# The memory output projection and the FFN norm by quarters of 288 frames in pairs of rows, on one Trainium2 core

## The chip, the cores and the metric

The kernel runs on one core of a Trainium2 chip (trn2). The metric is the device time of one execution in microseconds (us). The kernel before was run three times: median 1674.61 us, lowest 1671.82, highest 1675.45. One further execution was recorded by the hardware profiler; durations below are from that one.

## What is computed

One inference step of a one-layer streaming encoder, for 1024 prompt frames and 8 × 16 sample frames (1152 frames in all, D_MODEL = 1024). The part that matters here, cut from the reference:

```python
def rmsnorm(x, g):
    y = xf * lax.rsqrt(jnp.mean(xf * xf, axis=-1, keepdims=True) + EPS)
    return (y * g.astype(jnp.float32)).astype(x.dtype)

def memory_attend(x, mem_k, mem_v, g, w_q, w_o):
    q = (rmsnorm(x, g) @ w_q).reshape(B, T, MEM_HEADS, MEM_HD)
    s = jnp.einsum('bqhd,bkhd->bhqk', q, mem_k.astype(q.dtype)).astype(jnp.float32) * MEM_SCALE
    p = jax.nn.softmax(s, axis=-1).astype(x.dtype)
    o = jnp.einsum('bhqk,bkhd->bqhd', p, mem_v.astype(x.dtype)).reshape(B, T, MEM_HEADS * MEM_HD)
    return o @ w_o
...
    x = x + mixed @ p['w_out']
    x = x + memory_attend(x, mem_k, mem_v, p['g_mem_q'], p['w_mem_q'], p['w_mem_o'])
    y, conv_new = conv_ffn(x, conv0, p['g_ffn'], p['w_ffn_up'], p['w_ffn_conv'], p['b_ffn_conv'], p['w_ffn_down'])
    x = x + y
```

`conv_ffn` begins with `rmsnorm(x, g) @ w_up`. The change touches `o @ w_o` (the memory output projection), the sum `x + memory_attend(...)`, and the norm at the head of `conv_ffn`.

## The kernel before

The program is written out by hand: each engine has its own list of instructions, in the order of the program text, and waits on semaphores. Nothing reorders an engine's list.

The residual `x` lies in SBUF as [128 partitions, 8 rows, 1152 frames]; a **row** is one block of 128 of the 1024 model dimensions, a **quarter** 288 frames, a **half** 576. A matmul that should be precise is made as three float32r products, hi·hi, lo·hi and hi·lo (`split_products`, L2675), from a rounded part `hi` and a rest `lo` of each operand.

**Turns.** Memory attention runs as `for n in range(N_MEM + 3)` on PE, ACT and DVE (N_MEM = 12 tiles of frames: 8 of 128 prompt frames, `NTILE`, and 4 of sample frames). In turn n PE makes the scores of tile n (L3279 for the sample tiles), then, from turn 8 on, one chunk of the output projection, then turns the sample tiles' outputs (L3302), multiplies probabilities by values for tile n−2 (L3335, L3293), and transposes the probabilities of tile n−1 (L3348). DVE, in its turn n, takes the row maximum (L2438), copies half of the transposed probabilities out of PSUM (`m_probT`, L2450; ACT copies the other half, L1681), inverts the sums (L2460), normalises (`m_prob`, L2463), makes the low part `om_lo` of an output tile (L2385, after ACT's `om_hi`, L1685), and adds one projection chunk to the residual (`memory_residual`, L2396). The turns end with turn 14.

**The output projection.** `memory_output(d)` (L3260) makes one chunk: one row by one quarter, 12 matmuls of 288 columns, into one of six PSUM banks (`MO_BANKS`). It waits for the weights (`w_split`), for the attention output of that quarter (`om_split`) and, if the bank was used by an earlier chunk, for the DVE add that emptied it (`g_evac`). There are 32 chunks: all 8 rows of the first half, then of the second (`MO_CHUNKS`). `MO_EARLY` = 7 of them run within turns 8 to 14, alternating between banks 1 and 3; the others follow the turns:

```python
MO_EARLY = 7
MO_BANKS = [(1, 3)[d % 2] for d in range(MO_EARLY)] + [0] + [(2, 4, 0, 3, 1, 5)[d % 6] for d in range(N_MO - 8)]
MO_SUMS = 17
```

The weights of two rows form a pair (slot). Two pairs lie in `w_hi`/`w_lo` at a time, so two of the four are loaded and split a second time for the second half (`load_again`, ACT `round_output_weights` L1730, POOL `split_again` L1220). SP loads the residual rows back by pairs (L1040): rows 0 to 3 after the eighth tile's scores, rows 6, 7 and 4, 5 later.

**The norm.** Per half p: ACT squares each finished row (`square_half`), DVE adds the squares up (`add_square`, L2399, one [128 x 576] add for each of 7), PE sums over the partitions with a matmul against ones (`half_sums`, L3357), ACT takes the root, DVE inverts it (`half_inverse`), PE spreads the result over the partitions (`half_spread`, L3366), DVE multiplies row by row with the gain (`scale_rows`, L2414, 8 of [128 x 576] per half). Half 0's sums and spread stand behind chunks 17 and 18; those of half 1 stand within the first unit of the FFN, behind its products (1, 0) and (2, 0).

**The FFN's first unit.** The up-projection is made by seven products for each half p (`up_product`, L3399, 12 matmuls each), whose operands are sums and differences of the scaled rows (`combine`, L2426), each rounded by ACT and split by DVE (`split_part`, L2431, into `c0`, `c1`, `xq`). In the first unit they are made in the order `FIRST_ORDER`: half 0's seven, then half 1's. In the meantime POOL and ACT prepare the up-projection's weights. From the second unit on the stage repeats. The finished residual rows also go back to memory (`x_mid`, `store_x`), 8 transfers of 576 KB.

Of the kernel before, what the change touches and what calls it, by code (L numbers as in the profile page):

```python
# [154 lines left out]
HF = T // 2  # L155
QF = T // 4

W_END = W_MO + 6
# [6 lines left out]
MO_LAST = {3: 0, 7: 1, 19: 2, 23: 3, 27: 4, 31: 5}  # L165
MO_SLOT = [0] * 4 + [1] * 4 + [2] * 4 + [3] * 4 + [2] * 4 + [3] * 4 + [4] * 4 + [5] * 4
MO_BANKS = [(1, 3)[d % 2] for d in range(MO_EARLY)] + [0] + [(2, 4, 0, 3, 1, 5)[d % 6] for d in range(N_MO - 8)]
MO_SUMS = 17
# [7 lines left out]
def mo_bank_before(d):  # L176

    return max((n for n in range(d) if MO_BANKS[n] == MO_BANKS[d]), default=None)


def mo_last_in(b):

    return max(n for n in range(N_MO) if MO_BANKS[n] == b)


PART_HI = ((0, 1, 2, 3, 4, 5, 6), (0, 1, 4, 2, 5, 3, 6))
PART_LO = ((0, 1, 2, 3, 4, 5, 6), (0, 1, 2, 4, 3, 5, 6))
# [10 lines left out]
def half_rows(p):  # L198

    return [m for pair in (MO_ROWS if p == 0 else MO_ROWS[2:] + MO_ROWS[:2]) for m in pair]  # L200


SCALE_AFTER = {18: (0, 1), 19: (2, 3), 20: (4, 5), 21: (6, 7)}
ADD_AFTER = {20: 1, 22: 2, 24: 3, 26: 4, 28: 5, 30: 6}
SPLIT_IN_MO = {22: 0, 23: 1, 26: 2, 29: 3, 30: 4}
SUM_IN_MO = {24: (0,), 25: (1,), 27: (2,), 28: (3,)}
# [7 lines left out]
Q_Y = Q_FFN + 2  # L214
# [179 lines left out]
def build(nc, io):  # L394
    ctx = ExitStack()
    with ctx:
# [187 lines left out]
        m_probT = Region(off_b + 14 * ROW, 2 * ROW)("m_probT", [P, 4, 512])  # L584

        qm_pair = Region(off_b + 16 * ROW, 2 * ROW)("qm_pair", [P, DB // 2, 2, GH, 2 * DS])
        r = Region(off_a, off_b - off_a)
        mk_c = r("mk_c", [P, DB // 2, 2, GH, MEM])
        mv_c = r("mv_c", [P, DB // 2, 2, 2, GH * P])
        m_max = r("m_max", [P, 2, GH])  # L590
# [27 lines left out]
        stat = [Region(off_a if p == 0 else at_rstd, 6912)(f"stat{p}", [P, 3, HF]) for p in range(2)]  # L618
        half_root = Region(at_rstd + 6912, 64)("half_root", [P, 2, 6])
# [21 lines left out]
        bank += [ctx.enter_context(nc.psum_tensor(f"bank{i}", [P, 512], F32))[:] for i in range(4, 6)]  # L641
        pair = ctx.enter_context(nc.psum_tensor("pair", [P, 1024], F32))
        bank += [pair[:, 0:512], pair[:, 512:1024]]
        spread_half = pair[:].rearrange("p (h n) -> p h n", h=2)[:, :, 0:QF]
# [98 lines left out]
        def half_of(p):  # L743
            return slice(HF * p, HF * p + HF)
# [9 lines left out]
        def act_hi_of(i, p):  # L754

            if p == 0:
                return c0[:, 2 * i]
            return (c1[:, 0], c1[:, 2], c1[:, 5], xq[:, 0:4, 0], c1[:, 4], c1[:, 7], xq[:, 0:4, 1])[i]

        def act_lo_of(i, p):  # L760

            if p == 0:
                return c0[:, 2 * i + 1]
            return (c1[:, 1], c1[:, 3], c1[:, 6], xq[:, 0:4, 2], xq[:, 0:4, 3], xq[:, 4:8, 2], xq[:, 4:8, 3])[i]
# [10 lines left out]
        def half_square(p, j):  # L775

            return stat[p][:, 0] if j == 0 else stat[p][:, 1 + j % 2]
# [94 lines left out]
        def _(sp):  # L872
# [143 lines left out]
            stream(W_OUT + 4, W_MO + 2)  # L1016
# [5 lines left out]
            for n in (2, 3):  # L1022
                load_again(W_MO + n, W_MO + MO_ROWS[n][0] // 2)

            sp.wait_ge(w_used, W_MO)

            for p in range(DB // 2):
# [3 lines left out]
            for k in range(2):  # L1031
                sp.wait_ge(xb_out[k], 16 * KB // 2)


            for n, through, count in ((0, ms_ready, NTILE), (1, qm_pair_ready, 1), (3, ms_ready, N_MEM),
                                      (2, m_turned, DB // 2)):
                if n == 0:
                    sp.wait_ge(qm_pair_ready, 1)
                sp.wait_ge(through, count)
                sp.dma_start(x[:, 2 * n:2 * n + 2], io["x_mid"][:, 2 * n:2 * n + 2]).then_inc(x_in_again[n], 16)  # L1040
                if n == 1:
                    load_again(W_MO + 4, W_MO)

            def store_x(d):

                p, first = d // (N_MO // 2), MO_CHUNKS[d][0] - 1
                sp.wait_ge(g_evac, G_MO + d + 1)
                sp.dma_start(io["x_mid"][:, first:first + 2, half_of(p)], x[:, first:first + 2, half_of(p)]).then_inc(x_out[p], 16)
# [19 lines left out]
            sp.dma_start(conv0[:], io["conv0"]).then_inc(conv_moved, 16)  # L1068
            sp.wait_ge(mt_done, 2 * N_MEM)
            load_up(0, W_FFN, 0)  # L1070
            load_again(W_MO + 5, W_MO + 1)
            for d in range(3, N_MO, 4):
                store_x(d)
# [62 lines left out]
        def _(pool):  # L1136
# [58 lines left out]

            def up_low(u, i):
# [33 lines left out]
            split_again(W_MO + 4)  # L1230
            split_again(W_MO + 5)
# [63 lines left out]
        def _(act):  # L1295
# [386 lines left out]

            def round_output(c):
# [3 lines left out]
            for n in range(N_MEM + 3):  # L1687
# [2001 lines left out]
```

## Time and profile before

| | before |
|---|---|
| runs, median (lowest to highest) | 1674.61 us (1671.82 to 1675.45) |
| profiled execution, its own time | 1671.71 us |
| profiled execution, span on the core | 1669.9 us |
| granted TensorE clock, mean | 0.992 |
| PE busy | 1625.0 us (97%) |
| DVE busy | 1171.4 us (70%) |
| ACT busy | 675.1 us (40%) |
| POOL busy | 471.2 us (28%) |

The span is that of the instructions; the execution's own time has 1.8 us more around it. PE is busy through nearly all of the program, so time is lost or won where PE stands still or runs at a lower clock. The stretch that the change touches runs from 784.27 us (turn 8) to 904.66 us (the start of the FFN's second unit), counted from the start of the span.

### The profile page before, as it was taken

To read this page: it belongs to the slowest core of one execution; us is meant where nothing else is said; L and a number is where in the kernel's file an instruction comes from. 1 tells how busy PE (TensorE), PEld (TensorE's weight loads), DVE (VectorE), ACT (ScalarE), POOL (GpSimd) and SP (SyncE) were. 2 spreads that over 40 slices of the span, in tenths; PEclk is the share of its full clock that TensorE was granted. 3 is DMA by queue.
4 is the path that set the end of the run, shared out by engine and by line. 5 is a ranking of instruction groups with operands and counts; after the bars stand their busy time and mean duration, and the time that the engine had idled before them with its cause. 6 is when DMAs were issued, how large, how long until landed. Compare 5 with 4: busy or idle time off the path is not lost.

```text
span 1669.9 us, 29448 instructions
## 1 busy us (share of the span) xinstructions
PE 1625.0 (97%) x11153; PEld 1500.0 (90%) x11153; DVE 1171.4 (70%) x1602; ACT 675.1 (40%) x1283; POOL 471.2 (28%) x246
## 2 busy tenths in 40 slices
PE   9999999999999999999987999999999999999998
PEld 8999889776667799998887999999999999999987
DVE  7583577896666755437588888888888867766765
ACT  7320122586566542106344555555555542011022
POOL 2683142000000214331424333332223322433332
PEclk9999999999999999999989999999999999999999
DMA  5322110320222314316412122222222236223213
GB/s 211 99 82 83 63 62 37 111 85 16 75 90 70 115 56 152 122 38 271 173 59 69 61 79 79 79 79 78 64 65 67 79 115 230 84 78 107 88 54 114
DMA packets 71236, 155.93 MB, mean 93 GB/s; under 512 B 29680, under 2 KB 32976, under 8 KB 68336
## 3 DMA queue, kind: packets, MB, share of 16 engines
q1 hardware_dynamic: 68848, 145.33, 25.5%
q10 hardware_dynamic: 2304, 9.44, 1.7%
q8 instruction: 58, 0.95, 0.2%
q14 instruction: 26, 0.21, 0.0%
HBM read 119.61 MB, written 32.86 MB: 91 GB/s over the span
## 4 chain that ended last, share of the span: by engine, by line
PE 89%; DVE 5%; issue 2%; ACT 2%; POOL 1%; DMA 1%; SPq 0%; DVEq 0%; ACTq 0%; POOLq 0%
PE scores L2675 21%; PE scores L3399 20%; PE bank L2675 10%; PE bank L3399 8%; PE pair L2675 7%; PE scores L2981 3%; PE bank L3041 3%; PE pair L3065 2%; PE scores L2771 2%; PE scores L2693 1%; DVE kbuf L2203 1%; PE pair L3335 1%; PE pair L2684 1%; PE scores L3004 1%; PE pair L3099 1%
## 5 line engine op out<-in xcount | busy, mean ns | idle before, releaser
L3399 PE MATMUL scores<-c,up_w 128*128 128x288 f32 x2464 | 364.4, 297 | 10.0 <-DVE c L2431 3.2
L3399 PEld LDWEIGHTS scores<-c,up_w 128*128 128x128 f32 x2464 | 343.5, 190 | 11.8 <-issue 8.7
L1142 POOL TENSOR_TENSOR w_hi<-w_raw,zero 128x1024 fp32r<-128x1024 f32 x32 | 64.0, 2001 | 578.7 <-DVE prob L2219 262.2
L2675 PE MATMUL scores<-s_hi,w_down 128*128 128x384 f32 (+2 forms) x484 | 132.8, 334 | 0.0
L1876 ACT ACTIVATE s_hi<-s_raw 128x1152 fp32r<-128x1152 f32 x22 | 24.3, 1157 | 178.5 <-DMA s_raw<-s_mid 178.5
L2675 PEld LDWEIGHTS scores<-s_hi,w_down 128*128 128x128 f32 x484 | 88.1, 188 | 0.6
L1272 POOL TENSOR_TENSOR w_down<-down_raw,zero 128x1024 fp32r<-128x1024 f32 x20 | 37.9, 1894 | 175.4 <-PE scores L2675 80.2
L1145 POOL TENSOR_TENSOR w_lo<-w_raw,w_hi 128x1024 fp32r<-128x1024 f32 x32 | 86.6, 2707 | 2.5
L2675 PE MATMUL scores<-act_hi,w_hi 128*128 128x384 f32 x240 | 81.7, 340 | 0.9 <-POOL w_lo L1145 0.9
L2602 DVE TENSOR_TENSOR xd<-scores,xd 128x384 f32<-128x384 f32 x108 | 58.8, 553 | 33.3 <-PE scores L2675 33.3
L3399 PE MATMUL bank<-xq,up_w 128*128 128x288 f32 x528 | 79.0, 299 | 2.1 <-issue 2.1
L2675 PE MATMUL scores<-s_lo,w_down 128*128 128x384 f32 (+2 forms) x242 | 80.8, 334 | 0.0
L2675 PE MATMUL scores<-act_lo,w_hi 128*128 128x384 f32 x240 | 80.7, 336 | 0.0
L2675 PE MATMUL scores<-act_hi,w_lo 128*128 128x384 f32 x240 | 80.7, 336 | 0.0
L3399 PE MATMUL bank<-c,up_w 128*128 128x288 f32 x528 | 77.9, 297 | 1.6 <-DVE ext L2503 1.6
L3399 PEld LDWEIGHTS bank<-xq,up_w 128*128 128x128 f32 x528 | 74.2, 191 | 2.4 <-issue 2.4
L2524 DVE TENSOR_TENSOR up_w<-x,up_w 128x512 fp32r<-128x512 f32 x61 | 58.4, 957 | 23.9 <-ACT up_w L1750 22.9
L3399 PEld LDWEIGHTS bank<-c,up_w 128*128 128x128 f32 x528 | 72.8, 188 | 2.1 <-DVE ext L2503 1.1
L1781 ACT ACTIVATE conv<-ext,consts 128x1168 f32<-128x1168 f32 x44 | 60.1, 1366 | 35.7 <-DVE ext L2503 34.7
L2509 DVE SCALAR_TENSOR_TENSOR conv<-ext,consts,conv 128x1168 f32<-128x1168 f32 x44 | 64.9, 1475 | 11.7 <-ACT conv_new L1784 11.7
L2981 PE MATMUL scores<-k_pass,q_pass 128*128 128x512 f32 (+3 forms) x192 | 70.0, 494 | 0.4 <-ACT prob L1441 0.4
L3041 PEld LDWEIGHTS bank<-ident,prob 128*128 128x128 f32 x452 | 50.4, 141 | 22.2 <-issue 12.3
(464 smaller groups left out, 4267.4 us busy)
## 6 DMA issues: line engine op xcount, KB each, us to landing
w_raw<-wstream SPq DMA_DIRECT2D x42, 512.0 KB, 3.6
s_raw<-s_mid SPq DMA_DIRECT2D x11, 1152.0 KB, 5.4
up_raw<-wstream SPq DMA_DIRECT2D x22, 512.0 KB, 4.2
x<-wstream SPq DMA_DIRECT2D x22, 512.0 KB, 4.3
s_mid<-conv SPq DMA_DIRECT2D x22, 512.0 KB, 2.8
down_raw<-wstream SPq DMA_DIRECT2D x22, 512.0 KB, 4.8
x_blk<-xT ACTq DMA_DIRECT2D x8, 576.0 KB, 4.7
x_mid<-x_blk ACTq DMA_DIRECT2D x8, 576.0 KB, 3.1
```

Source lines behind the costliest of these rows:

```text
L1142: pool.tensor_tensor(w_hi[:, k], w_raw[:, k], zero[:].unsqueeze(2).to_broadcast([P, KB, P]), ALU.add).then_inc(w_rounded, 1)
L1145: pool.tensor_tensor(w_lo[:, k], w_raw[:, k], w_hi[:, k].bitcast(F32), ALU.subtract).then_inc(w_split, 1)
L1272: pool.tensor_tensor(w_down[k][:, 0], down_raw[:, k], zero[:].unsqueeze(2).to_broadcast([P, KB, P]), ALU.add).then_inc(w_rounded, 1)
L1781: act.activation(conv[:, ab, 0:EXT - 2], ext[:, ab, 0:EXT - 2], ACT.Identity, bias=conv_bias(blk), scale=conv_tap(blk, 0))
L2509: own_v(dve.scalar_tensor_tensor(c, ext[:, ab, 1:EXT - 1], conv_tap(u + NFF * ab, 1), c, ALU.mult, ALU.add))
L2524: dve.tensor_tensor(up_w[i][:, 1], up_source(par, i), up_w[i][:, 0].bitcast(F32), ALU.subtract).then_inc(up_ready, 1)
L2602: dve.tensor_tensor(xd[:, m, frames(c)], bank[DOWN_BANKS[q % 8]][:, 0:CH], xd[:, m, frames(c)], ALU.add).then_inc(g_evac, 1)
L2675: mm = pe.matmul(out, w[:, k, at + kb], x(kb), start=first and kb == 0 and n == 0, stop=last and kb == n_kb - 1 and n == 2)
L2771: mm = pe.matmul(bank[c][:, 0:CH], w[:, 0, kb], x[:, at, frames(c)], start=i == 0 and n == 0, stop=i == KB - 1 and n == 2)
L2981: mm = pe.matmul(S[hh][:, at:end], q_pass[i % 2][:, hh, tile(j)], k_pass[i % 2][:, hh, at - first:end - first], start=True, stop=True)
L3041: mm = pe.transpose(bank[4 + g % 2][:, tile(b)], taken(t, hh)[:, tile(4 * k + b)], ident[:])
L3399: mm = pe.matmul(bank[acc][:, 0:QF], up_w[i][:, w, tile(kb)], b[:, kb], start=i in (0, 1, 3) and kb == 0 and n == 0, stop=kb == 3 and n == ...
```

## The change

The projection and the norm work by quarters in pairs of rows.

- A chunk is now two rows (a pair, one slot) by one quarter: 24 matmuls into two banks. There are 16 chunks, quarter by quarter. Six of them run in turns 9 to 14; each of these uses both banks 1 and 3. The later ones rotate over the pairs of banks (0, 1), (2, 3), (4, 5).
- DVE adds an early chunk to the residual by two adds of 288 columns, a later one by a single add of [128 x 2 x 288].
- All four weight pairs stay on chip: two in `w_hi`/`w_lo`, two in a new `mo_w`, split by POOL in turns 8 and 9 (`pool.wait_ge(ms_ready, NTILE + 1 + n)`). The second loading and splitting is gone from SP, ACT and POOL.
- SP loads residual rows 6, 7 and 4, 5 before the memory caches, rows 0 to 3 after them.
- The norm has four quarters: four squares of [128 x 2 x 288] on ACT, three adds of squares and one add of the two halves of the sum on DVE (`add_rows`), three one-column sums and three spreads on PE, eight scales of 288 columns. The adds of quarter 0's squares stand in DVE's turns 12 to 14. Sums stand behind chunks 6, 9 and 13, spreads behind 7, 10 and 14; quarter 3's sums stand behind product (1, 0) of the first unit, its spread behind product (3, 0).
- The residual is stored by 16 transfers of 288 KB.

```diff
-MO_ROWS = ((0, 1), (2, 3), (6, 7), (4, 5))
-MO_CHUNKS = [(m, h) for pair in MO_ROWS for m in pair for h in range(2)]
-MO_CHUNKS += [(m, 2 + h) for pair in MO_ROWS[2:] + MO_ROWS[:2] for m in pair for h in range(2)]
+MO_ROWS = ((6, 7), (4, 5), (0, 1), (2, 3))
+MO_CHUNKS = [(slot, q) for q in range(4) for slot in ((0, 1, 2, 3) if q < 3 else (2, 3, 0, 1))]
...
-MO_EARLY = 7
+MO_EARLY = 6
...
-MO_BANKS = [(1, 3)[d % 2] for d in range(MO_EARLY)] + [0] + [(2, 4, 0, 3, 1, 5)[d % 6] for d in range(N_MO - 8)]
-MO_SUMS = 17
+MO_BANKS = [(1, 3)] * MO_EARLY + [((0, 1), (2, 3), (4, 5))[(d + 2) % 3] for d in range(N_MO - MO_EARLY)]
+SUM_BEHIND, SPREAD_BEHIND = {6: 0, 9: 1, 13: 2}, {7: 0, 10: 1, 14: 2}
...
-            for n in (2, 3):
+            for n in range(2):
                 load_again(W_MO + n, W_MO + MO_ROWS[n][0] // 2)
...
+            load_residual(3)
+            load_residual(2)
+            load_again(W_MO + 2, W_MO + MO_ROWS[2][0] // 2)
+            sp.wait_ge(w_used, W_MO)
+            load_caches(0)
+            load_caches(1)
+            load_again(W_MO + 3, W_MO + MO_ROWS[3][0] // 2)
+            load_caches(2)
+            load_caches(3)
...
+            for n in range(2):
+                slot = W_MO + 2 + n
+                k = slot % 2
+                pool.wait_ge(w_loaded[k], 16 * (slot // 2) + 16)
+                pool.wait_ge(ms_ready, NTILE + 1 + n)
+                pool.tensor_tensor(mo_w[n][:, 0], w_raw[:, k], zero[:].unsqueeze(2).to_broadcast([P, KB, P]),
+                                   ALU.add).then_inc(w_rounded, 1)
+                pool.wait_ge(w_rounded, slot - 1)
+                pool.tensor_tensor(mo_w[n][:, 1], w_raw[:, k], mo_w[n][:, 0].bitcast(F32),
+                                   ALU.subtract).then_inc(w_split, 1)
...
-                dve.tensor_tensor(x[:, m, quarter(q)], bank[MO_BANKS[d]][:, 0:QF], x[:, m, quarter(q)],
-                                  ALU.add).then_inc(g_evac, 1)
+                if d < MO_EARLY:
+                    for row, b in enumerate(MO_BANKS[d]):
+                        last = dve.tensor_tensor(mo_part(d)[:, row], bank[b][:, 0:QF], mo_part(d)[:, row], ALU.add)
+                    last.then_inc(g_evac, 1)
+                else:
+                    dve.tensor_tensor(mo_part(d), bank_pair[MO_BANKS[d][0]], mo_part(d), ALU.add).then_inc(g_evac, 1)
...
-                if 0 <= n - NTILE < MO_EARLY:
-                    memory_residual(n - NTILE)
+                if n - NTILE >= 4:
+                    add_square(0, n - NTILE - 3)
+                if n - NTILE == 6:
+                    add_rows(0)
+                if 0 < n - NTILE <= MO_EARLY:
+                    memory_residual(n - NTILE - 1)
...
-                if 0 <= n - NTILE < MO_EARLY:
-                    memory_output(n - NTILE)
+                if 0 < n - NTILE <= MO_EARLY:
+                    memory_output(n - NTILE - 1)
...
                 if (i, p) == (1, 0):
-                    half_sums(1)
-                if (i, p) == (2, 0):
-                    half_spread(1)
+                    quarter_sums(3)
+                if (i, p) == (3, 0):
+                    quarter_spread(3)
```

How the instructions stand on DVE in turns 12 and 13, from the copy of turn 12 to the residual add of turn 13 (`x<-scores,x` is the add of a chunk to the residual). Before:

```order
L2450 COPY m_probT<-bank 128x128 [waits m_pv,mt_done]
L2385 TENSOR_TENSOR om_lo<-pair,om_hi 128x4x32 [waits om_rounded]
L2396 TENSOR_TENSOR x<-scores,x 128x288 [waits g_done,x_in_again1]
L2385 TENSOR_TENSOR om_lo<-pair,om_hi 128x4x32 [waits om_rounded]
L2396 TENSOR_TENSOR x<-scores,x 128x288 [waits g_done,x_in_again1]
```

And with the change:

```order
L2489 COPY m_probT<-bank 128x128 [waits m_pv,mt_done]
L2417 TENSOR_TENSOR om_lo<-pair,om_hi 128x4x32 [waits om_rounded]
L2439 TENSOR_TENSOR stat_179<-stat_179,stat_next_182 128x576 [waits x_squared]
L2430 TENSOR_TENSOR x<-scores,x 128x288 [waits g_done,x_in_again1]
L2430 TENSOR_TENSOR x<-scores,x 128x288
L2417 TENSOR_TENSOR om_lo<-pair,om_hi 128x4x32 [waits om_rounded]
L2439 TENSOR_TENSOR stat_179<-stat_179,stat_next_181 128x576 [waits x_summed,x_squared]
L2430 TENSOR_TENSOR x<-scores,x 128x288 [waits g_done,x_in_again3]
L2430 TENSOR_TENSOR x<-scores,x 128x288
```

An add of squares now stands ahead of each turn's residual adds, and there are two adds where there was one.

How they stand on DVE behind the last chunk's residual add, as far as the first scale of the last piece of the norm (`c_` is an operand of the up-projection, `ext<-scores,kept_a` a result of the first unit). Before:

```order
L2396 TENSOR_TENSOR x<-bank,x 128x288 [waits w_used,x_in_again1]
L2431 TENSOR_TENSOR c_159<-x,c_159 128x1152 [waits x_rounded]
L2403 TENSOR_TENSOR stat_178<-stat_178 128x576 [waits x_summed,x_squared]
L2407 RECIPROCAL half_root<-half_root 96x6 [waits sum_used]
```

And with the change:

```order
L2433 TENSOR_TENSOR x<-bank,x 128x2x288 [waits w_used,x_in_again2]
L2453 SCALAR_TENSOR_TENSOR x<-x,consts,pair 128x288 [waits x_out0,y_spread]
L2453 SCALAR_TENSOR_TENSOR x<-x,consts,pair 128x288 x3
L2439 TENSOR_TENSOR stat_180<-stat_180,stat_next_182 128x576 [waits x_summed,x_squared]
L2443 TENSOR_TENSOR stat_180<-stat_180 128x288 [waits x_summed]
L2470 TENSOR_TENSOR c_161<-x,c_161 128x1152 [waits x_rounded]
L2593 MEMSET ext 128x2x2 [waits w_used]
L2559 COPY ext<-conv_165 128x8x2 [waits conv_moved]
L2559 COPY ext<-conv_165 128x8x2
L2470 TENSOR_TENSOR c_161<-x,c_161 128x1152 [waits x_rounded]
L2447 RECIPROCAL quarter_root<-quarter_root 96x3 [waits sum_used]
```

Four scales of the third quarter, an add of the two halves of the sum, the filling of `ext` and a second split stand between the last residual add and the last reciprocal.

## Rows read from the trace of the kernel before

**Rows 1.** Windows, three stretches: us; busy PE, PEld, DVE, ACT, POOL; clock, DMA, GB/s

```profile
core 0: us, PE busy (x) PEld busy (x) DVE busy (x) ACT busy (x) POOL busy (x), PEclk, DMA share, GB/s
784.27:810.91 26.64, 26.64 (x334) 22.34 (x333) 11.93 (x32) 9.02 (x30) 4.53 (x2) 1.00 0.32 126
810.91:860.10 49.19, 45.19 (x327) 44.72 (x325) 35.98 (x47) 17.77 (x25) 21.10 (x12) 0.93 0.39 144
860.10:904.66 44.56, 31.31 (x192) 29.91 (x193) 38.17 (x44) 20.07 (x29) 14.57 (x9) 0.85 0.21 74
```

**Rows 2.** Waits of PE, 768 to 810.9 us: releaser, us in total, times, longest

```profile
PE pair L3335 <- ACT m_probT L1681: 0.5, 1, 0.5
```

**Rows 3.** Waits of PE, 810.91 to 904.66 us

```profile
PE pair L3357 <- DVE stat L2403: 7.6, 2, 4.0
PE scores L3399 <- DVE c L2431: 3.2, 1, 3.2
PE scores L3399 <- DVE x L2396: 2.4, 1, 2.4
```

**Rows 4.** Timeline of PE, first matmuls of chunks: start us, us, instruction

```profile
785.27 0.40 PE L2675 MATMUL scores<-om_hi,w_hi 128*128 128x288 f32 x1
...
799.67 0.40 PE L2675 MATMUL scores<-om_hi,w_hi 128*128 128x288 f32 x1
...
802.88 0.38 PE L2675 MATMUL scores<-om_hi,w_hi 128*128 128x288 f32 x1
...
806.07 0.38 PE L2675 MATMUL scores<-om_hi,w_hi 128*128 128x288 f32 x1
...
809.08 0.40 PE L2675 MATMUL scores<-om_hi,w_hi 128*128 128x288 f32 x1
```

**Rows 5.** Timeline of DVE, residual adds and one add of squares

```profile
799.52 0.45 DVE L2396 TENSOR_TENSOR x<-scores,x 128x288 f32<-128x288 f32 x1
...
804.11 0.45 DVE L2396 TENSOR_TENSOR x<-scores,x 128x288 f32<-128x288 f32 x1
...
806.76 0.45 DVE L2396 TENSOR_TENSOR x<-scores,x 128x288 f32<-128x288 f32 x1
...
808.69 0.45 DVE L2396 TENSOR_TENSOR x<-scores,x 128x288 f32<-128x288 f32 x1
...
819.05 0.45 DVE L2396 TENSOR_TENSOR x<-scores,x 128x288 f32<-128x288 f32 x1
819.42 0.45 DVE L2396 TENSOR_TENSOR x<-bank,x 128x288 f32<-128x288 f32 x1
...
844.73 0.75 DVE L2403 TENSOR_TENSOR stat<-stat 128x576 f32<-128x576 f32 x1
845.40 0.45 DVE L2396 TENSOR_TENSOR x<-bank,x 128x288 f32<-128x288 f32 x1
```

**Rows 6.** Timeline of ACT in turn 7 to 8, the copy of the transposed probabilities

```profile
785.20 0.61 ACT L1681 ACTIVATE m_probT<-bank 128x512 f32<-128x512 f32 x1
```

**Rows 7.** Groups of POOL, 801 to 852 us: xcount, busy us, mean ns, idle before

```profile
L1142 POOL TENSOR_TENSOR w_hi<-w_raw,zero 128x1024 fp32r<-128x1024 f32 x2 | 3.8, 1894 | 48.5 <-PE scores L2675 48.5
```

**Rows 8.** Chain that ended last, in order of time: start us, us, what

```profile
832.65 2.08 PE pair L3357 x12
834.74 3.09 PE scores L2675 x12
837.83 1.53 PE pair L3366 x12
...
844.16 4.77 PE scores L2675 x36
```

**Rows 9.** Timeline of DVE behind the projection's last matmul

```profile
868.40 0.45 DVE L2396 TENSOR_TENSOR x<-bank,x 128x288 f32<-128x288 f32 x1
...
876.82 5.89 DVE L2414 SCALAR_TENSOR_TENSOR x<-x,consts,pair 128x576 f32<-128x576 f32 x8 [0.28 <-PE pair L3366]
...
897.74 2.43 DVE L2431 TENSOR_TENSOR xq<-x,xq 128x1152 fp32r<-128x1152 f32 x1
```

**Rows 10.** Groups of DVE by form, 810.91 to 904.66 us

```profile
L2403 DVE TENSOR_TENSOR stat<-stat 128x576 f32<-128x576 f32 x14 | 16.4, 1174 | 5.1 <-ACT stat L1720 4.9
```

More of the change, by code:

```diff
@@ L195, in part_split, with made_no, part_made, summed_no @@
     return 2 * KB + 7 * p + PART_LO[p].index(i) + 1
[L198 to L206, printed above, removed]
+B_ORDER = [step for p in range(2) for step in
+           [("scaled", 2 * p + h, half) for h in range(2) for half in range(2)] + [("combined", p, n) for n in range(4)]]
+def made_no(*which):
+    return B_ORDER.index(which) + 1
+def part_made(i, p):
+    q = 2 * p
+    return made_no(*(("scaled", q, 0), ("scaled", q, 1), ("combined", p, 1), ("combined", p, 3), ("combined", p, 0),
+                     ("combined", p, 2), ("scaled", q + 1, 1))[i])
+def summed_no(q, j):
+    return 2 * KB + 4 * q + j
 FIRST_ORDER = [(i, p) for p in range(2) for i in range(7)]
@@ L741, in quarter, with mo_part @@
             return slice(QF * q, QF * q + QF)
-        def half_of(p):
-            return slice(HF * p, HF * p + HF)
+        def mo_part(d):
+            slot, q = MO_CHUNKS[d]
+            first = MO_ROWS[slot][0]
+            return x[:, first:first + 2, quarter(q)]
         def x_part(rows, q):
@@ new lines, in quarter_inverse, with scale_rows @@
+            def quarter_inverse(q):
+                dve.wait_ge(sum_used, Q_FFN + q + 1)
+                dve.reciprocal(quarter_root[0:NF, q], quarter_root[0:NF, q]).then_inc(rstd_ready, 1)
+            def scale_rows(q, half):
+                dve.wait_ge(y_spread, q + 1)
+                dve.wait_ge(x_out[q % 2], 64 * (q // 2) + 64)
+                for m in range(4 * half, 4 * half + 4):
+                    last = dve.scalar_tensor_tensor(x[:, m, quarter(q)], x[:, m, quarter(q)], const("g_ffn", m),
+                                                    bank[6 + q % 2][:, 0:QF], ALU.mult, ALU.mult)
+                last.then_inc(b_made, 1)
@@ L3267, in memory_output @@
                     pe.wait_ge(g_evac, G_MO + mo_bank_before(d) + 1)
-                mm = split_products(bank[MO_BANKS[d]][:, 0:QF], MO_SLOT[d] % 2, 4 * (m % 2), 4,
-                                    lambda kb: om_hi[:, kb, quarter(q)], lambda kb: om_lo[:, kb, quarter(q)])
+                k, weights = (slot, (w_hi, w_lo)) if slot < 2 else (0, [mo_w[slot - 2][:, n:n + 1] for n in range(2)])
+                for row, b in enumerate(MO_BANKS[d]):
+                    mm = split_products(bank[b][:, 0:QF], k, 4 * row, 4, lambda kb: om_hi[:, kb, quarter(q)],
+                                        lambda kb: om_lo[:, kb, quarter(q)], weights=weights)
                 mm.then_inc(w_used if d in MO_LAST else g_done, 1)
@@ L3303, in turn_memory_values, with quarter_sums, quarter_spread @@
                 mm.then_inc(m_turned, 1)
+            def quarter_sums(q):
+                pe.wait_ge(x_summed, summed_no(q, 4))
+                if q >= 2:
+                    pe.wait_ge(b_made, made_no("scaled", q - 2, 1))
+                for t in range(3):
+                    mm = pe.matmul(bank[6 + q % 2][0:NF, 480 + t:481 + t], stat[q % 2][:, 0, NF * t:NF * t + NF],
+                                   ones[:, 0:1], start=True, stop=True)
+                mm.then_inc(sum_ready, 1)
+            def quarter_spread(q):
+                pe.wait_ge(rstd_ready, 3 + q)
+                if q == 1:
+                    pe.wait_ge(om_split, N_MEM)
+                for t in range(3):
+                    mm = pe.matmul(bank[6 + q % 2][:, NF * t:NF * t + NF],
+                                   quarter_root[0:NF, q, t:t + 1].to_broadcast([NF, P]), ident[0:NF, 0:NF], start=True,
+                                   stop=True)
+                mm.then_inc(y_spread, 1)
             for n in range(N_MEM + 3):
```

307 lines of the change are left out of this document (153 added, 154 removed).

## The prediction

> **What bounds the kernel now.** PE is busy for 97% of the program, so I look for the places where it is not. I read the windows first [rows 1]. The turns 8 to 14 are full: PE is busy in all 26.64 us, at clock 1.00. The rest of the projection takes 49.19 us with PE busy in 45.19 and the clock at 0.93; the first unit of the FFN takes 44.56 us with PE busy in 31.31 and the clock at 0.85. So the change can win only in the last two stretches, and can only lose in the first.
>
> The waits of PE say on whom it waits. In the turns there is one wait in 43 us, 0.5 us [rows 2]; none is on a weight or on a residual load. Behind the turns it waits on DVE: 7.6 us for the sums of squares (4.0 within the projection, so 3.6 in the first unit), 3.2 for a split operand and 2.4 for a residual add [rows 3]. After such a wait PE runs on at the lower of its two clocks (1.2 and 2.4 GHz): the chunk behind the first sums takes 3.09 us where three chunks elsewhere take 4.77, or 1.59 each [rows 8].
>
> **Early loads and weights kept on chip** I cost at nothing. No wait in rows 2 or 3 is on a load, so residual rows that come earlier, and the second load and split that goes, end no wait. Their cover is that the rows are used only after turn 9. What the removed splits take off POOL is weighed under the rivals.
>
> **Term 1: turns 8 to 14.** Before, a chunk has its bank to itself for two turns, since banks 1 and 3 alternate. Now each pair chunk fills both, so it waits until DVE has added the one before. DVE makes those adds at the end of a turn's list, behind the copy of the transposes with which PE ends the same turn; the chunk of the next turn is first, or behind the sample tile's scores, in PE's list. I take the place of the add in the old trace and put the second one 0.37 us behind it, as two adds stand at 819.05 and 819.42; the last takes 0.45 [rows 5].
> - Turns 10 and 11: the adds start at 799.52 and end at 799.52 + 0.37 + 0.45 = 800.34; the chunk could start at 799.67 [rows 4, 5]. Loss 0.7 each, 1.4 (turn 10's rows read the same, 4 us earlier).
> - Turn 12, with no scores ahead of it: 804.11 + 0.82 = 804.93 against 802.88. Loss 2.0.
> - Turn 13: an add of squares now stands ahead. Such an add keeps DVE for 845.40 − 844.73 = 0.67 us [rows 5], so 806.76 + 0.67 + 0.82 = 808.25 against 806.07. Loss 2.2.
> - Turn 14: 808.69 + 0.67 + 0.82 = 810.18 against 809.08. Loss 1.1.
> - Turn 8 loses the chunk that covered the copy of probabilities: PE would be ready at 785.27 [rows 4], ACT's copy ends at 785.20 + 0.61 = 785.81 [rows 6]. That is 0.5 us. POOL's new splits start in this turn; should one hold up DVE's normalising for the whole of its 1.89 us [rows 7], it is up to 1.9. I take 1.2.
>
> The six losses are 6.7 + 1.2 = 7.9, say **+8**. Bounds: 5, if adds come a few tenths sooner in each turn, and 9.
>
> The Trainium skill ("Perfetto Trace Analysis", section "Matmuls") says that independent groups of matmuls should rotate through PSUM banks, so that emptying one overlaps the next group. It speaks against these turns. By the rule alone each of five waits would be the emptying, 0.82 us, 4.1 in all, and the sum below would be about +1.3; the rows give 6.7, because the emptying stands behind other work of the same engine.
>
> **Term 2: the rest of the projection.** Before, 49.2 us: 25 row chunks × 1.59 = 39.8, sums 2.1, spread 1.5, the wait for sums 4.0 and 1.5 for the slow chunk [rows 3, 8], 48.9 in all. With the change 12 row chunks instead of 7 run in the turns; these 5 × 1.59 = 8.0 us only move. So 41.2 us is to be beaten. After: 20 × 1.59 = 31.8; three sums and three spreads with half the columns, at 0.6 and 0.8 us (half of 2.08 and 1.53, the sums at the higher clock), 4.2. The first two sums and spreads have a pair chunk of 3.2 us between them, enough. The third inverse stands behind a split, an add of squares and a combination on DVE, so I expect a wait of 2 us and 1.7 for matmuls at the lower clock after it. 31.8 + 4.2 + 3.7 = 39.7, so **−1.5**. Bounds: −5.2 if nothing waits, 0 if there is one more such wait.
>
> **Term 3: the first unit.** Its work is the same: 14 products, sums and a spread. Where DVE stands when PE ends the projection decides. Before, its last residual add starts at 868.40, 8.3 us after PE's end at 860.10; the last scale takes 5.89 us; the list ends at 897.74 + 2.43 = 900.2 [rows 9]. Now the last scale is half as long, −2.9. DVE's lag at the projection's end should shrink: its list from the thirteenth pair chunk's add to the last one (three combinations or splits more than PE's 10 us have room for) gives about 3.3 instead of 8.3 us. The last scale can't start that much sooner, though: the spread stands one product later (1.6), and a square, an add of squares and an add of rows must follow the last residual add, as before. The surest part is −2.9 + 1.6 = −1.3; the best is the lag's 5.0 with 1.8 less in DVE's list, −6.8; the worst 0. I take **−2.5**, nearer to the sure part, since the 12 splits that follow alternate with ACT's roundings and PE's products as before.
>
> **Sum:** +8 − 1.5 − 2.5 = +4.0 us on the profiled execution's own 1671.7, that is 1675.7. The median of the runs is 2.9 above that execution, so I predict **1678.6**. About 0.2%, 3.3 us, is what a measurement of this kernel can tell from no change.
>
> **Rival A, faster: DVE gets free of POOL.** The adds of squares take 1174 ns in the mean [rows 10], though one without company takes 0.75 [rows 5]: 14 × 0.42 = 5.9 us. They met POOL, busy for 21.1 us in the projection [rows 1]. The second splits go, and the early adds move into the turns. If all of DVE's waits then vanish from the projection (term 2 at −5.2) and the lag goes whole (term 3 at −6.8), the sum is 8 − 5.2 − 6.8 = −4.0: 1670.6. It decides when terms 2 and 3 together pass −11. The lower bound of term 1 gives 3 us more. For it: every long wait of PE is on DVE. Against it: POOL's preparation of the first up-projection weights stays where it was, and that is most of its work there. The Trainium skill ("SBUF — State Buffer", section "Who interferes with whom") tells of an exclusive lock between a DVE operation with two operands in SBUF and a GpSimd operation that reads SBUF; the 1174 against 750 ns agree with it, and by it each overlap that goes is a whole gain.
>
> **Rival B, slower still: DVE becomes the bound.** DVE's list in the projection shrinks less than PE's. It was busy for 35.98 of 49.19 us, so it stood idle for 13.2 [rows 1]. It loses five row adds (1.9) and gets four short adds and fewer long ones, 2.7 us less in all: 33.3. If it keeps its 13.2 us of idle time, because squares, roots and spreads are now waited for three times instead of once, the stretch takes 46.5 instead of 41.2: term 2 becomes +5.3, the sum 8 + 5.3 − 2.5 = +10.8: 1685.4. It decides from an idle time of about 8 us in the new 41.2. Against it: a quarter's chain is shorter than a half's.
>
> **Rival C, no change.** If the adds come soon enough that term 1 is only 4 to 5, or terms 2 and 3 give 7, the terms cancel: 1674.6. The early loads alone can't do it, since nothing waits for them.
>
> **Chances.** Forecast 0.45, A 0.22, B 0.18, C 0.15. The forecast's own range, from the bounds of term 1 and of a half of the others', is +1 to +8: a third of it lies within 0.2%, the rest above. A is faster by over 0.2% in most of its cases, 0.19. So faster 0.19; within 0.2%: 0.03 of A, 0.13 of the forecast and 0.15 of C, 0.31; slower 0.32 of the forecast and 0.18 of B, 0.50. The range takes in most of A, down to 1668.5 with a low term 1 in part, and B's value with half a term of room, 1687.
>
> **What would show it.** In the profile of the changed kernel: PE waits on residual adds at the head of turns 10 to 14, some 0.7, 0.7, 2.0, 2.2 and 1.1 us, where it had none; the last chunk then ends about 6.5 us later than 860.1 (+8 − 1.5); the stretch from there to the second unit is about 42 instead of 44.6 us. Term 1 is wrong if the turns show no such waits; term 2 if the third spread is waited for by much more, or not at all; term 3 if the stretch behind the projection is shorter than 38 us. A time below 1671 would mean rival A, one above 1683 rival B.

## The result, and the profile after

The changed kernel takes 1678.53 us (median of 10 runs, 1676.66 to 1679.68). The kernel before, run beside it, takes 1672.33 us (10 runs, 1670.14 to 1676.97). The ratio is 1.0026, with a 95% interval of 1.0015 to 1.0038: about 4 us slower (2.5 to 6.4). The two medians themselves lie 6.2 us apart, near the upper end of that interval, and the two profiled executions 8.0 us, 1677.9 against 1669.9 us of span; the profiled one of the changed kernel is its slowest of the ten. The places of the loss are read from the profiles, its size from the ratio.

The three stretches of [rows 1] in the changed kernel, cut at the same places: the start of turn 8, the end of the last early chunk, the end of the projection, the start of the FFN's second unit. Columns as there.

```profile
core 0: us, PE busy (x) PEld busy (x) DVE busy (x) ACT busy (x) POOL busy (x), PEclk, DMA share, GB/s
784.01:831.20 47.19, 38.44 (x392) 33.33 (x392) 17.49 (x38) 11.18 (x34) 12.37 (x6) 0.93 0.29 105
831.20:872.50 41.30, 36.67 (x280) 35.73 (x279) 35.83 (x53) 19.24 (x27) 8.83 (x6) 1.00 0.21 73
872.50:912.66 40.16, 29.26 (x181) 28.21 (x181) 33.54 (x42) 14.45 (x23) 15.08 (x9) 0.87 0.17 60
```

The first stretch holds 12 row chunks where it held 7, so 26.6 + 5 × 1.59 = 34.6 us would be no loss; it takes 47.2, **+12.6**. The second takes 41.3 where 49.2 − 8.0 = 41.2 was to be beaten, **+0.1**. The third takes 40.2 instead of 44.6, **−4.4**. The sum is +8.3; turn 8 begins 0.26 us sooner than before, which leaves the 8.0 between the spans. In both kernels the rest, from the second unit on, takes 765.2 us (1669.9 − 904.66 and 1677.9 − 912.66).

PE's waits from turn 7 to the second unit (releaser, us in total, times, longest), which answer to [rows 2, 3]:

```profile
PE scores L2740 <- DVE x L2430: 7.6, 5, 2.1
PE pair L3387 <- DVE quarter_root L2447: 4.4, 3, 2.5
PE bank L3467 <- DVE ext L2568: 4.3, 1, 4.3
PE pair L3377 <- DVE stat L2443: 3.7, 2, 3.5
...
PE pair L3422 <- ACT m_probT L1710: 1.0, 2, 0.5
PE bank L3435 <- DVE m_prob L2502: 0.6, 1, 0.6
```

The first line is new: five waits on residual adds. The timeline of PE shows where they stand, each at the first matmul of a chunk, and what the last two chunks look like inside, which answers to [rows 4]:

```profile
797.49 0.37 PE L2740 MATMUL scores<-om_hi,w_hi 128*128 128x288 f32 x1 [0.74 <-DVE x L2430]
...
804.00 0.37 PE L2740 MATMUL scores<-om_hi,mo_w 128*128 128x288 f32 x1 [0.74 <-DVE x L2430]
...
810.93 0.37 PE L2740 MATMUL scores<-om_hi,mo_w 128*128 128x288 f32 x1 [1.93 <-DVE x L2430]
...
818.00 0.37 PE L2740 MATMUL scores<-om_hi,w_hi 128*128 128x288 f32 x1 [2.07 <-DVE x L2430]
```

```profile
819.28 0.29 PE L2740 MATMUL scores<-om_hi,w_hi 128*128 128x288 f32 x1
819.41 0.38 PE L2740 MATMUL scores<-om_lo,w_hi 128*128 128x288 f32 x1
819.58 0.44 PE L2740 MATMUL scores<-om_hi,w_lo 128*128 128x288 f32 x1
819.82 0.44 PE L2740 MATMUL scores<-om_hi,w_hi 128*128 128x288 f32 x1
...
826.30 0.58 PE L2740 MATMUL scores<-om_hi,w_hi 128*128 128x288 f32 x1 [2.12 <-DVE x L2430]
826.68 0.44 PE L2740 MATMUL scores<-om_lo,w_hi 128*128 128x288 f32 x1
826.92 0.44 PE L2740 MATMUL scores<-om_hi,w_lo 128*128 128x288 f32 x1
```

The waits are 0.74, 0.74, 1.93, 2.07 and 2.12 us in the turns 10 to 14. Within the last two chunks matmuls stand 0.24 us apart (819.58 and 819.82, 826.68 and 826.92): PE is at the lower of its two clocks there, while the first matmuls of turn 13's chunk, down to 819.41, stand 0.13 us apart; and the granted clock of the stretch is 0.93 where it was 1.00 [rows 1]. The chain that ended last (start us, us, what) has the price, 4.90 us for turn 13's chunk against 3.40 for turn 11's:

```profile
804.00 3.40 PE scores L2740 x24
...
818.00 4.90 PE scores L2740 x24
```

Turn 14's chunk runs from 826.30 to the next chunk's start at 831.24, 4.94. DVE's timeline of turn 9, whose adds release the chunk of turn 10, answers to [rows 5]:

```profile
795.79 0.29 DVE L2489 COPY m_probT<-bank 128x128 f32<-128x128 f32 x1 [4.12 <-PE bank L3435]
796.00 0.15 DVE L2499 RECIPROCAL m_sum<-m_sum 128x1 f32<-128x1 f32 x1
796.19 0.43 DVE L2502 TENSOR_TENSOR m_prob<-m_prob,m_sum 128x256 f32<-128x256 f32 x1
796.53 0.82 DVE L2430 TENSOR_TENSOR x<-scores,x 128x288 f32<-128x288 f32 x2
```

The copy starts with the end of PE's transposes, the adds follow at 796.53, and the next chunk at 797.49. DVE had been idle for 4.12 us ahead of the copy.

Behind the projection, DVE's last residual add and its last scales, which answer to [rows 9]:

```profile
873.79 0.75 DVE L2433 TENSOR_TENSOR x<-bank,x 128x576 f32<-128x576 f32 x1
...
885.56 3.48 DVE L2453 SCALAR_TENSOR_TENSOR x<-x,consts,pair 128x288 f32<-128x288 f32 x8
```

### The profile page after: what moved, and what is told of

It reads as the page before. It is cut to its first block, busy times and chain, and to the rows that moved or that the text cites. A ratio compares the mean times of both kernels' runs of the same rounds, so it can differ in the third digit from the quotient of the medians.

```text
span 1677.9 us, 29423 instructions
## 1 busy us (share of the span) xinstructions
PE 1626.7 (97%) x11153; PEld 1501.1 (89%) x11153; DVE 1172.2 (70%) x1612; ACT 673.1 (40%) x1283; POOL 466.2 (28%) x244
## 4 chain that ended last, share of the span: by engine, by line
PE 86%; DVE 7%; issue 3%; ACT 2%; POOL 1%; DMA 0%; SPq 0%; DVEq 0%; ACTq 0%; POOLq 0%
PE scores L2740 20%; PE scores L3467 19%; PE bank L2740 10%; PE bank L3467 8%; PE pair L2740 7%; PE scores L3046 3%; PE bank L3106 3%; PE pair L3130 2%; PE scores L2836 2%; PE scores L2758 1%; DVE kbuf L2235 1%; PE pair L2749 1%; PE scores L3069 1%; PE pair L3164 1%; PE pair L3160 1%
## 5 line engine op out<-in xcount | busy, mean ns | idle before, releaser
L1167 POOL TENSOR_TENSOR w_hi<-w_raw,zero 128x1024 fp32r<-128x1024 f32 x30 | 59.3, 1975 | 530.9 <-DVE prob L2251 262.2
L1170 POOL TENSOR_TENSOR w_lo<-w_raw,w_hi 128x1024 fp32r<-128x1024 f32 x30 | 81.2, 2708 | 2.4
```

Source lines behind the costliest of these rows:

```text
L1167: pool.tensor_tensor(w_hi[:, k], w_raw[:, k], zero[:].unsqueeze(2).to_broadcast([P, KB, P]), ALU.add).then_inc(w_rounded, 1)
```

## The experiments

Twelve kernels. Ratios are to the kernel before, run in the same batch; its median goes from 1672.0 to 1674.2 us from batch to batch, so kernels of different batches are compared by their ratios. Lengths of stretches are cut as above, the first at the end of the sixth pair chunk.

**The adds ahead of the copy.** In DVE's turn, `memory_residual` moves up:

```diff
                 if 0 <= n - 3 < NTILE:
                     split_output(n - 3)
+                if 0 < n - NTILE <= MO_EARLY:
+                    memory_residual(n - NTILE - 1)
                 if 1 <= n <= N_MEM:
                     c = n - 1
                     dve.wait_ge(mt_done, 2 * c + 2)
...
-                if 0 < n - NTILE <= MO_EARLY:
-                    memory_residual(n - NTILE - 1)
```

> The changed kernel, with the residual adds of turns 9 to 14 moved ahead of the copy of the transposed probabilities in DVE's list of the same turn; nothing else. Theory 1 (the turns lose time because the adds stand behind the end of the turn in DVE's list): DVE is idle for 4 to 5.7 us ahead of that copy, so the adds are done before the next chunk comes; the five waits of 0.74, 0.74, 1.93, 2.07 and 2.12 us (7.6 in all) go, and with them the two chunks at the lower clock (4.9 and 4.8 instead of 3.4 us, 2.9). The stretch from turn 8 to the end of the last early chunk falls from 47.1 to about 36.6 us; if nothing takes it back, the kernel takes 1668 us, 10 less than the changed one and 4 less than the one before. Rival (DVE is the bound behind the turns, rival B of the prediction): the waits go as well, but the stretches behind grow by most of it, and the kernel gains 3 us at most.

Measured: 1669.04 us, ratio 0.9978 (0.9970 to 0.9987), 9.5 us less than the changed kernel by the medians and 8.0 by the ratios, and faster than the one before. Its windows, and DVE in a turn:

```profile
784.38:820.40 36.02, 34.86 (x394) 30.31 (x393) 17.10 (x38) 11.20 (x34) 11.85 (x6) 1.00 0.37 137
820.40:863.00 42.60, 39.17 (x280) 38.70 (x279) 37.38 (x56) 19.36 (x27) 8.99 (x7) 0.92 0.21 71
863.00:901.83 38.83, 30.49 (x183) 29.44 (x182) 30.90 (x38) 14.37 (x23) 13.80 (x9) 0.82 0.17 62
```

```profile
800.61 0.82 DVE L2430 TENSOR_TENSOR x<-scores,x 128x288 f32<-128x288 f32 x2 [2.39 <-PE scores L2739]
801.91 0.29 DVE L2491 COPY m_probT<-bank 128x128 f32<-128x128 f32 x1 [0.49 <-PE bank L3434]
802.12 0.15 DVE L2501 RECIPROCAL m_sum<-m_sum 128x1 f32<-128x1 f32 x1
802.31 0.43 DVE L2504 TENSOR_TENSOR m_prob<-m_prob,m_sum 128x256 f32<-128x256 f32 x1
```

The adds now fill the time in which DVE waited for PE, and are done before the transposes are. No wait of PE on a residual add is left in the turns; the first stretch takes 36.0 us at clock 1.00, 11.2 less. The stretches behind take 42.6 and 38.8, together as long as in the changed kernel (81.4 and 81.5): nothing is given back. Theory 1 stands, and rival B's price, as a loss behind the turns, does not.

**One bank for the early chunks of the kernel before.**

```diff
-MO_BANKS = [(1, 3)[d % 2] for d in range(MO_EARLY)] + [0] + [(2, 4, 0, 3, 1, 5)[d % 6] for d in range(N_MO - 8)]
+MO_BANKS = [1] * MO_EARLY + [0] + [(2, 4, 0, 3, 1, 5)[d % 6] for d in range(N_MO - 8)]
```

> The kernel before, with bank 1 for all seven early chunks instead of banks 1 and 3 in turn; nothing else. Theory 1 (sharing the bank from one turn to the next makes PE wait for DVE's add at the end of the turn): with one add a turn and no add of squares ahead, six waits of about 0.8, 0.4, 0.4, 1.8, 1.2 and 0.2 us, 4.9 in all, a part of the 7.6 of the change; the kernel is 3 to 5 us slower than before. Rival (the waits of the change come from its pairs of rows and its adds of squares, not from the banks): no wait of over 0.3 us, no change in time.

Measured: 1675.79 us, ratio 1.0024 (1.0013 to 1.0035). PE waits on the adds in the turns 9 to 13, and none shows in turn 14, where 0.2 us was expected. The three longest of the five waits:

```profile
791.73 0.37 PE L2675 MATMUL scores<-om_hi,w_hi 128*128 128x288 f32 x1 [0.77 <-DVE x L2396]
...
806.51 0.37 PE L2675 MATMUL scores<-om_hi,w_hi 128*128 128x288 f32 x1 [1.57 <-DVE x L2396]
...
810.97 0.37 PE L2675 MATMUL scores<-om_hi,w_hi 128*128 128x288 f32 x1 [1.04 <-DVE x L2396]
```

The five are 0.77, 0.37, 0.37, 1.57 and 1.04 us, 4.1 in all, and the kernel takes 3.8 us more, with single rows and with no add of squares in between. Sharing the bank with the turn before is enough to make the loss. The changed kernel's waits in the turns 10 to 12 are 0.37, 0.37 and 0.36 us longer than these, which is the second add [rows 5]; in turn 13 it is 1.03, the second add and the 0.67 of an add of squares. This is also the check on the order of magnitude: the same arithmetic on DVE's list gave 4.9.

**POOL's splits a turn later.**

```diff
-                pool.wait_ge(ms_ready, NTILE + 1 + n)
+                pool.wait_ge(ms_ready, NTILE + 2 + n)
```

> The changed kernel, with POOL's splits of the two extra weight pairs one turn later (turns 9 and 10 instead of 8 and 9). Theory 1 (the split holds up DVE's normalising in turn 8, 2.93 us there against 1.23 in the kernel before): normalising is back at 1.2 us, PE's wait of 0.64 us on it goes, the kernel gains 0.6 us, 1677.9 against 1678.5, hardly to be told by the times; the row of the normalising tells it. Rival (it is the order of the turns that makes the wait, not POOL): the row stays at 2.9 us and the wait stays.

Measured: 1677.67 us, ratio 1.0030 (1.0019 to 1.0041). DVE's normalising of turn 8 in the changed kernel, and with POOL later; then POOL's own rows in the changed kernel, a split and, much later, the first sum of up-projection weights:

```profile
785.30 2.93 DVE L2502 TENSOR_TENSOR m_prob<-m_prob,m_sum 128x1024 f32<-128x1024 f32 x1
```

```profile
785.89 1.22 DVE L2502 TENSOR_TENSOR m_prob<-m_prob,m_sum 128x1024 f32<-128x1024 f32 x1
```

```profile
785.26 1.89 POOL L1226 TENSOR_TENSOR mo_w<-w_raw,zero 128x1024 fp32r<-128x1024 f32 x1 [25.70 <-PE scores L3345]
...
823.54 1.28 POOL L1239 TENSOR_TENSOR up_raw<-up_raw 128x512 f32<-128x512 f32 x1 [28.59 <-DMA up_raw<-wstream]
```

In the changed kernel POOL's first split ran from 785.26 to 787.15, and the normalising that began at 785.30 took 2.93 us; without it, 1.22. PE's wait on `m_prob` (0.6 us) is gone. The row decides for theory 1; the 0.9 us between the medians are less than the spread of either kernel's runs.

**POOL's first weight sum held back.**

```diff
+            pool.wait_ge(g_evac, G_MO + MO_EARLY)
             up_sum_3(0)
```

> The changed kernel, with POOL's first sum of up-projection weights held until the last early chunk has been added to the residual. In the changed kernel's profile that sum (1.28 us) ran beside the add of squares of turn 14, which took 1.69 us instead of 0.75, and PE's wait there was 2.12 us where 1.1 was forecast. If POOL is the cause, the add takes 0.75 and the wait 1.17 us in this profile, and the kernel is the same or up to 1 us faster, 1677.5 to 1678.5. If not, the row stays at 1.7.

Measured: 1677.45 us, ratio 1.0021 (1.0010 to 1.0033). The add of squares ahead of turn 14's chunk in the changed kernel, then in this one, and PE's wait for that chunk in this one:

```profile
823.73 1.69 DVE L2439 TENSOR_TENSOR stat<-stat,stat_next 128x576 f32<-128x576 f32 x1
```

```profile
823.55 0.75 DVE L2440 TENSOR_TENSOR stat<-stat,stat_next 128x576 f32<-128x576 f32 x1
```

```profile
825.18 0.37 PE L2741 MATMUL scores<-om_hi,w_hi 128*128 128x288 f32 x1 [1.17 <-DVE x L2431]
```

The add takes 0.75 us instead of 1.69, and the wait is 1.17, as forecast for turn 14. In the runs with the splits or the reciprocals moved POOL's sum happened to miss the add as well, and PE's five waits add up to 6.7 us there too.

**The early loads undone.** `load_residual(3)` and `load_residual(2)` move from ahead of the memory caches to ahead of `load_residual(0)`.

> The changed kernel, with the loads of residual rows 6, 7 and 4, 5 moved back behind the memory caches and the eighth tile's scores, ahead of rows 0 to 3. Theory of the prediction (nothing waits for these loads, so their early place is worth nothing): 1678.5 us as the changed kernel, no wait of PE on a load, though the first residual add of turn 9 may now come a few tenths later. Rival (the early loads are what keeps the first early chunks from waiting): a wait of DVE on the load of rows 6, 7 in turn 9 and of PE behind it in turn 10, 2 us or more.

Measured: 1678.84 us, ratio 1.0032 (1.0022 to 1.0042), and no wait of DVE or PE on a load. The loads' place is worth nothing, as costed.

**The second and third reciprocal earlier.** `quarter_inverse(1)` moves right behind `memory_residual(9)`, `quarter_inverse(2)` right behind `memory_residual(13)`.

> The changed kernel, with the second and the third reciprocal of the norm earlier in DVE's list, each right behind the residual add of the chunk behind which its sums stand. Theory 1 (the spreads are late because the reciprocals stand behind splits and an add of squares): the waits of 1.57 and 2.53 us ahead of the second and third spread go, the projection ends 4 us sooner; what of it is kept shows in the first unit. If DVE's list is the bound there, the first unit grows by the same 4 us and the kernel stays at 1678.5; if PE is, the kernel gains 4, 1674.5. I expect it to be nearer to the first: 0 to 2 us gained. Rival (the roots on ACT are late, not the reciprocals): the waits stay as they are.

Measured: 1678.38 us, ratio 1.0040 (1.0025 to 1.0054), no gain. Its windows:

```profile
784.45:827.70 43.25, 35.44 (x393) 30.35 (x393) 16.56 (x38) 11.19 (x34) 12.01 (x6) 1.00 0.31 114
827.70:866.20 38.50, 36.30 (x280) 35.59 (x278) 32.16 (x50) 17.26 (x25) 10.13 (x6) 1.00 0.20 70
866.20:910.30 44.10, 30.36 (x183) 29.30 (x182) 35.56 (x44) 16.35 (x26) 13.63 (x9) 0.81 0.17 61
```

The waits ahead of the spreads shrink from 4.4 to 0.6 us and the projection takes 38.5 instead of 41.3 us. The first unit takes 44.1 instead of 40.2, and PE's wait for the last sums of squares there is 6.8 instead of 3.5. What PE wins in the projection it waits for behind it. DVE's last residual add shows why:

```profile
870.80 0.75 DVE L2433 TENSOR_TENSOR x<-bank,x 128x576 f32<-128x576 f32 x1
```

It starts 43.1 us behind the end of the turns (827.70), in the changed kernel 42.6 (873.79 − 831.20), although PE is done 2.8 us sooner. So DVE's list, with the squares and roots of ACT that it waits for, is the bound there.

**Combinations**, all with the adds ahead of the copy. *Add rows* is DVE's add of the two halves of a sum of squares; without it, `quarter_sums` accumulates both rows, six matmuls instead of three:

```diff
                 for t in range(3):
-                    mm = pe.matmul(bank[6 + q % 2][0:NF, 480 + t:481 + t], stat[q % 2][:, 0, NF * t:NF * t + NF],
-                                   ones[:, 0:1], start=True, stop=True)
+                    for row in range(2):
+                        mm = pe.matmul(bank[6 + q % 2][0:NF, 480 + t:481 + t], stat[q % 2][:, row, NF * t:NF * t + NF],
+                                       ones[:, 0:1], start=row == 0, stop=row == 1)
```

The three edits together:

> The three edits together: residual adds ahead of the copy, POOL's splits a turn later, the second and third reciprocal earlier. If the parts add up as they were measured alone (9.5, 0.9 and 0 us): 1668 us. If DVE is the bound behind the turns, the earlier reciprocals end the waits in the projection (3.4 us and two slow chunks, 3.0) and the first unit takes 4 to 6 us more, so 1668 as well. If it is not, now that the projection begins sooner: 1664 or less.

Without add rows:

> The kernel with the residual adds ahead of the copy, and besides without DVE's four adds of the two halves of a sum of squares: PE sums both halves in the same bank, six matmuls a quarter instead of three. Takes 4 x 0.46 us off DVE's list (the last took 1.51 beside POOL, so up to 2.9) and adds about 4 x 0.3 us to PE's. If DVE's list is the bound from the turns to the second unit, the kernel gains 1 to 2 us, 1667 to 1668; if PE's work is, it loses 1, 1670.

Without add rows, POOL later, and another order of the first unit (`quarter_inverse(3)` ahead of `split_part(0, 6)`, `scale_rows(3, ...)` ahead of `split_part(1, 0)` and `(1, 1)`, the spread behind product (2, 0)):

> As the one before, and besides POOL's splits a turn later and, in the first unit, the last reciprocal ahead of a split, the last scales ahead of two splits of the second half, and the last spread behind product (2, 0) instead of (3, 0). If the chain sums, root, spread, scale, combination sets the end of the first unit, the last scale starts about 3 us sooner and the kernel gains 2 to 3 us on the one before; if DVE's list as a whole does, whatever its order, 0 to 1 us (0.9 of it from POOL's splits).

All of these at once:

> All edits in one kernel: residual adds ahead of the copy, POOL's splits a turn later, the second and third reciprocal earlier, no adds of the two halves of a sum, and the first unit's order of the run before. If DVE's list is the bound from the projection on, the edits that shorten PE's waits add nothing to the shorter list: 1666 to 1667 us. If the waits of the projection still count, 1664.

The same with the changed kernel's order of the first unit, and then with the reciprocals late as well:

> Adds ahead of the copy, POOL's splits a turn later, the second and third reciprocal earlier, no adds of the two halves of a sum; the order of the first unit as in the changed kernel. If the first unit's order was what cost the last combination its gain (its first unit took 44.0 us against 41.5 with the changed kernel's order): 1665 to 1667 us, as good as or better than the three edits alone (0.9963 of the kernel before). If the earlier reciprocals and the shorter list exclude each other: 1669 again.

> The same with the second and third reciprocal where the changed kernel has them. If DVE's list sets the time and PE's waits in the projection are only paid there or in the first unit: the same time as the run beside it, within 1 us. If the waits count, 2 to 3 us slower than that.

| edits besides the adds ahead of the copy | us | ratio to before (95% interval) | three stretches, us |
|---|---|---|---|
| none | 1669.04 | 0.9978 (0.9970 to 0.9987) | 36.0, 42.6, 38.8 |
| POOL later, reciprocals earlier | 1666.85 | 0.9963 (0.9947 to 0.9978) | 35.1, 38.0, 41.5 |
| no add rows | 1668.59 | 0.9970 (0.9960 to 0.9980) | 36.0, 40.8, 38.9 |
| no add rows, POOL later, other order | 1667.29 | 0.9962 (0.9949 to 0.9976) | 35.2, 40.7, 40.7 |
| all of them | 1669.56 | 0.9979 (0.9970 to 0.9988) | 35.2, 38.0, 44.0 |
| no add rows, POOL later, reciprocals earlier | 1666.98 | 0.9949 (0.9934 to 0.9963) | 35.2, 38.0, 42.3 |
| no add rows, POOL later | 1666.80 | 0.9952 (0.9936 to 0.9967) | 35.2, 42.3, 39.5 |

The last two differ by 4.3 us in the projection and by 2.8 the other way in the first unit, and not in time: most of what PE is spared in one stretch it waits for in the next. The other order of the first unit brings nothing: with it the three stretches add up to 116.6 and 117.2 us (lines 4 and 5 of the table), without it, all else the same, to 117.0 and 115.5 (lines 7 and 6). Beside the earlier reciprocals it costs time, since the intervals of lines 5 and 6 don't meet; line 5, at 1669.56, also missed both of the times expected for it. My expectation of 2 to 3 us from that chain was wrong: the last scales do start sooner, 52.5 instead of 54.4 us behind the end of the turns (lines 4 and 7), but DVE's last split ends 77.3 us behind it instead of 77.7. That the shorter list is worth 1 to 2 us by itself is not settled, since the intervals of lines 1 and 3, and of 2 and 6, overlap. The lowest ratio, in the last line but one, is 0.5% below the kernel before; the intervals of lines 2, 4 and 7 overlap with its own.

## Why the prediction was right, term by term

The forecast was +4.0 us on the kernel before, by a mechanism: pair chunks that wait for adds at the end of DVE's list. The ratio gives about +4 (2.5 to 6.4), and the run that only moves the adds removes 8.0 us by the ratios. So the mechanism was right. The sizes were less so: in the profile the terms come to +8.3, twice the forecast. Without the 3.95 us of slow clock and POOL under term 1 they would come to about +4.3, and that only because terms 2 and 3 missed by +1.6 and −1.9 us, which cancel. That the time itself, 1678.6, was met to 0.1 us is chance too: the median of the kernel before fell by 2.3 us with more runs.

- **Term 1, forecast +8, measured +12.6 in the profile.** The waits were forecast as 0.7, 0.7, 2.0, 2.2 and 1.1 us and are 0.74, 0.74, 1.93, 2.07 and 2.12; the last is 1.17 where POOL's sum misses the add of squares. Turn 8 was put at 1.2 and shows two waits, 0.51 and 0.64. The run with the earlier reciprocals shows the same stretch at the full clock and with POOL's sum out of the way: 43.25 us, 43.25 − 34.6 = +8.7, against 8. What was left out is the clock: in the changed kernel's profile two chunks behind such waits ran at the lower one, 4.9 instead of 3.4 us, 1.5 each. In term 2 that price was counted behind a wait, in term 1 it was not. The 12.6 us are 8.7, twice 1.5 of this, and 0.95 of POOL ahead of turn 14.
- **Term 2, forecast −1.5, measured +0.1.** The third spread's wait was put at 2 us and is 2.53. The second, which I took as covered by its chunk, waits 1.57 us, because the second reciprocal stands behind a split and an add of squares too. The slow clock that I added behind the wait did not come in that profile (1.00). In all, PE stood still for 4.6 us there, where wait and slow clock were put at 3.7, and was busy for 36.7, where chunks, sums and spreads were put at 36.0.
- **Term 3, forecast −2.5, measured −4.4.** The last scales take 3.48 instead of 5.89 us [rows 9], 2.4 less where I had put 2.9. DVE's last residual add starts 1.3 us behind PE's end (873.79 against 872.5) instead of 8.3; I had put 3.3. The last scale starts 13.1 us behind PE's end where it was 16.7. I had left most of that out, and counted 1.6 us for the later place of the spread besides. Of PE's waits there the 3.2 on a split and the 2.4 on a residual add [rows 3] went, and one on `ext` grew from 0.8 to 4.3 us, which no term had; before:

```profile
PE bank L3399 <- DVE ext L2503: 0.8, 1, 0.8
```

- **Edits costed at nothing.** Right for the early loads. For the weights kept on chip, POOL's splits in turn 8 cost the 0.6 us that term 1 held in part.
- **Rival A** did not come: terms 2 and 3 together gave −4.3, not −11. DVE did get freer of POOL: the group of the adds of squares has 997 ns in the mean against 1174 [rows 10], so what it takes above 0.75 us each fell from 5.9 us in all to 12 × 0.25 = 3.0. But waits of 4.6 us stayed in the projection and one of 4.3 us came in the first unit. The group with the change:

```profile
L2439 DVE TENSOR_TENSOR stat<-stat,stat_next 128x576 f32<-128x576 f32 x12 | 12.0, 997 | 3.3 <-ACT stat_next L1719 3.3
```

- **Rival B** was half right. DVE is the bound from the turns to the second unit, as the run with the earlier reciprocals shows; but the change did not lose by it there. DVE's work behind the turns fell from 74.2 to 69.4 us, and DVE did not keep its idle time: in the projection it stood idle for 41.3 − 35.8 = 5.5 us, below the 8 from which the rival was to decide. Its price of +10.8 does not apply.
- **Rival C** falls with the interval, which leaves out no change: the turns alone cost more than the other stretches gave.

The bank rule that the Trainium skill gives ("Perfetto Trace Analysis", section "Matmuls") pointed at the right place, as the run with one bank shows. The remedy that it names was not the only one, though: with both banks still shared from turn to turn, a change of DVE's order alone ended the waits. No run gave the pair chunks other banks.

## What to carry to other kernels

When two engines hand a buffer back and forth, read from the timeline where in the other engine's list the release stands, not how long the release takes: an add of 0.8 us cost 0.7 to 2.1 us a turn, because it stood behind the work that only the end of the same turn could start, and was free once it stood in the idle time ahead of that. Price each new wait of PE with a slow clock that may follow it, in every term. And where an engine's list sets the end of a stretch, sparing the other engine waits moves them, so compare sums over both stretches before counting a gain.

## What the runs showed of the hardware

A DVE operation with two operands in SBUF was held up by a POOL operation that had started reading SBUF before it, for nearly all that was left of POOL's instruction: the normalising took 2.93 instead of 1.22 us, 1.71 more, where POOL's split had 1.85 us left to run; the add of squares took 1.69 instead of 0.75, 0.94 more, where POOL's sum had 1.09 left. The Trainium skill ("SBUF — State Buffer", section "Who interferes with whom") says that a DVE instruction with two SBUF inputs contends with a GpSimd instruction that reads SBUF, and that the lock on the ports they share is exclusive; these rows agree. The clock was not the same in profiles with nearly the same waits: of the changed kernel and the four runs on it that keep the five waits, one profile shows two slow chunks in the turns, three show one, and one shows none. I had taken the lower clock as the certain price of a wait; here it was a frequent one.
